# One block for the state space and the branches of a diffusion trunk, and earlier loads of two weight chunks

### What does this kernel compute?

```python
def trunk_layer(x, cvec, ctx, ...):
    sh1, sc1, gt1, sh2, sc2, gt2 = modulation(cvec, w_mod, b_mod)     # silu(c) @ w_mod + b_mod
    h = rmsnorm(x, g_norm1) * (1 + sc1) + sh1
    zin = h @ w_in
    ...
    o_attn = mla_attention(q_nope, q_rope, kn_all, kr_all, v_all) @ w_attn_out
    y_ssd, h_f, h_b = ssd_bidirectional(...)                            # chunks of 128 tokens, 16 heads
    yz = y_ssd * jax.nn.silu(zin[..., OFF_Z:OFF_XBC])
    o_ssd = rmsnorm(yz, g_ssd_norm) @ w_ssd_out
    o_conv = conformer_conv(zin[..., OFF_GLU:N_IN], ...)
    g_a, g_s, g_c = jnp.split(jax.nn.sigmoid(h @ w_gate + b_gate), N_BRANCH, axis=-1)
    x = x + gt1 * ((g_a * o_attn + g_s * o_ssd + g_c * o_conv) @ w_out)
    h2 = rmsnorm(x, g_norm2) * (1 + sc2) + sh2
    x = x + gt2 * peer(h2, w_peer_q, peer_keys, peer_u, peer_v)
```

### What was edited?

Both functions now return the programs of their engines in place of opening a block, and a new function joins them. GpSimd's start on `y` waits for a semaphore that VectorE's last sum sends; a wait for the state stores stands on VectorE ahead of the reductions of the convolution's norm. After the store of modulation chunk 9, SyncE loads up to the first branch's weights (chunks 10, 11 and `W_BR + 1`); before, it loaded chunk 10 there, and chunk 11 after the store of chunk 10. The rest of the diff is indentation.

```diff
 def ssd(K, l):
...
-    with nc.Block() as block:
-        @block.gpsimd
-        def _(pool):
+    def on_pool(pool):
...
     def on_sp(sp):
         def modulation(n):
             if n < LATE_SSD[-2]:
                 K.load_weights(sp, l, K.chunks.index(("big", W_MOD + max(n + 1, LATE_SSD[2]))) + 1)
             late.store(sp, n)
             late.load_bias(sp, l, n + 1)
             if n >= LATE_SSD[-2]:
-                K.load_weights(sp, l, K.chunks.index(("big", W_MOD + n + 1)) + 1)
+                K.load_weights(sp, l, K.chunks.index(("big", W_MOD + LATE_BRANCHES[0])) + 2)
...
     def on_dve(dve):
...
-                    y_last[(t, g)] = steps(nc.vector.tensor_tensor(yv, yv, tmp, ALU.add))
+                ins = nc.vector.tensor_tensor(yv, yv, tmp, ALU.add)
+                if u == units[-1]:
+                    ins.then_inc(S["y_summed"], 1)
+                else:
+                    y_last[(t, g)] = steps(ins)
...
+    return on_pool, on_sp, on_act, on_pe, on_dve
 
 def branches(K, l):
...
+    def on_pool(pool):
+        pool.wait_ge(S["y_summed"], 1)
         for t in range(T):
             nc.gpsimd.tensor_tensor(y[:, t, :], y[:, t, :], z[:, t, :], ALU.mult).then_inc(S["y_ready"], 1)
...
                 if LN_AFTER[br, h, m] == "mu":
                     dve.wait_ge(S["u_conv_done"], KD + 1)
+                    dve.wait_ge(S["stores"], 32 + 64)
...
+    return on_pool, on_sp, on_act, on_pe, on_dve
+
+def ssd_and_branches(K, l):
+    on_pool, on_sp, on_act, on_pe, on_dve = ssd(K, l)
+    then_pool, then_sp, then_act, then_pe, then_dve = branches(K, l)
+    with K.nc.Block() as block:
+        @block.gpsimd
+        def _(pool):
+            on_pool(pool)
+            then_pool(pool)
...
 def trunk_kernel(nc, io):
...
-        ssd(K, l)
-        branches(K, l)
+        ssd_and_branches(K, l)
```

More of the change, by code:

```diff
@@ new lines, in on_pool @@
+    def on_pool(pool):
+        late.finish(pool, LATE_SSD[0])
+        n_xw = skips = 0
+        for step, u in ssd_order():
+            if step == "MOD":
+                late.finish(pool, u)
+            if step in ("MOD", "GATE"):
+                continue
+            t, d, g = u
+            i = units.index(u)
+            if step == "AB0":
+                if i == 0:
+                    pool.wait_ge(S["dta_ready"], 1)
+                if i >= 2:
+                    K.wait_full(pool, ("YD", units[i - 2]))
+                    if n_xw:
+                        pool.wait_ge(S["xw_ready"], n_xw)
+                K.wait_taken(pool, ("xs", t, 1))
+                nc.gpsimd.tensor_tensor(h8(xdt[:, i % 2, :]), h8(xs[:, t, g * 512:(g + 1) * 512]), spread8(dt, u),
+                                        ALU.mult).then_inc(S["xdt_ready"], 1)
+            if step == "AB1" and state_of(u):
+                prev = [w for w in units[:i] if state_of(w)]
+                if prev:
+                    K.wait_full(pool, ("CS", prev[-1]))
+                else:
+                    pool.wait_ge(S["exps_ready"], 1)
+                pool.wait_ge(S["xdt_ready"], i + 1)
+                nc.gpsimd.tensor_tensor(h8(xw), h8(xdt[:, i % 2, :]), spread8(dend, u), ALU.mult).then_inc(S["xw_ready"], 1)
+                n_xw += 1
+            if step == "AB1" and skips < T and i in (0, 1, 2):
+                for j in (i,):
+                    nc.gpsimd.tensor_tensor(
+                        y[:, j, :].rearrange("p (h n) -> p h n", h=SH), xs[:, j, :].rearrange("p (h n) -> p h n", h=SH),
+                        K.row[:, R_D:R_D + SH].unsqueeze(2).to_broadcast([P, SH, SP_]), ALU.mult).then_inc(S["skip_ready"], 1)
+                skips = i + 1
@@ new lines, in on_sp, with modulation @@
+    def on_sp(sp):
+        def modulation(n):
+            if n < LATE_SSD[-2]:
+                K.load_weights(sp, l, K.chunks.index(("big", W_MOD + max(n + 1, LATE_SSD[2]))) + 1)
+            late.store(sp, n)
+            late.load_bias(sp, l, n + 1)
+            if n >= LATE_SSD[-2]:
+                K.load_weights(sp, l, K.chunks.index(("big", W_MOD + LATE_BRANCHES[0])) + 2)
+        late.load_bias(sp, l, LATE_SSD[0])
+        sp.dma_start(H, io["h0T"][bass.ds(l, 1)].rearrange("a p n -> p (a n)").rearrange("p (d n) -> p d n", d=2)).then_inc(S["ctx_loads"], 16)
+        modulation(LATE_SSD[0])
+        for step, u in ssd_order():
+            if step == "MOD":
+                modulation(u)
+            if step == "CS" and u[0] == 0:
+                K.wait_taken(sp, ("CS", u))
+                dst = io["new_state"][bass.ds(l, 1), u[1]].rearrange("a p n -> p (a n)")[:, u[2] * 512:(u[2] + 1) * 512]
+                sp.dma_start(dst, outs[:, u[2], :]).then_inc(S["stores"], 16)
+        sp.wait_ge(S["stores"], 32 + 64)
@@ new lines, in on_act, with load_sums @@
+    def on_act(act):
+        act.wait_ge(S["dt_abs"], 1)
+        nc.scalar.activation(ab, ab, ACT.Exp, scale=-1.0).then_inc(S["act_step"], 1)
+        nc.scalar.activation(A, K.row[:, R_ALOG:R_ALOG + 32], ACT.Exp).then_inc(S["act_step"], 1)
+        act.wait_ge(S["act_step"], 1)
+        nc.scalar.activation(ab, ab, ACT.Ln, bias=K.one).then_inc(S["dt_ln"], 1)
+        late.take(act, LATE_SSD[0])
+        K.wait_full(act, ("cumT", 0))
+        K.took(nc.scalar.copy(sumsT, K.bank(("cumT", 0))[0:96, 0:2 * P].rearrange("p (d n) -> p d n", d=2)), ("cumT", 0))
+        K.wait_taken(act, ("cumT", 0))
+        nc.scalar.dma_start(K.sums.rearrange("d c n -> c d n"), sumsT).then_inc(S["sums_stored"], 16)
+        def load_sums(i):
+            t, d, g = units[i]
+            src = bass.AP(tensor=K.sums.tensor, offset=(96 * d + 32 * t + 16 * d + 8 * g) * P, ap=[[0, P], [1, HG * P]])
+            nc.scalar.dma_start(seg[i % SUMS].rearrange("p a n -> p (a n)"), src).then_inc(S[f"sums_landed{i % SUMS}"], 16)
+        for t in range(T):
+            for c in range(2):
+                K.wait_full(act, ("xs", t, c))
+                K.took(nc.scalar.copy(xs[:, t, c * 512:(c + 1) * 512], K.bank(("xs", t, c))[:, :]), ("xs", t, c))
+        for g in range(SG):
+            K.wait_full(act, ("bt", g))
+            K.took(nc.scalar.copy(bt[:, :, g * SN:(g + 1) * SN],
+                                  K.bank(("bt", g))[:, 0:TOK].rearrange("p (t n) -> p t n", t=T)), ("bt", g))
+        act.wait_ge(S["sums_stored"], 16)
+        K.wait_full(act, ("xs", T - 1, 1))
+        for i in range(SUMS):
+            load_sums(i)
+        act.wait_ge(S["cum_ready"], 1)
+        nc.scalar.activation(ea, acum, ACT.Exp)
+        nc.scalar.activation(dend, dend, ACT.Exp)
+        nc.scalar.activation(etot, tot, ACT.Exp).then_inc(S["exps_ready"], 1)
+        for k in range(2 * len(units) + 1):
+            i = k // 2
+            if k < 2 * len(units):
+                t, d, g = units[i]
+                if k % 2 == 0:
+                    act.wait_ge(S[f"sums_landed{i % SUMS}"], 16 * (i // SUMS + 1))
+                for j in range(4):
+                    c = 32 * t + 16 * d + 8 * g + 4 * (k % 2) + j
+                    part = seg[i % SUMS][:, k % 2, j * P:(j + 1) * P]
+                    ins = nc.scalar.activation(part, part, ACT.Relu, scale=-1.0, bias=acum[:, c:c + 1])
+                ins.then_inc(S["decays_in"], 1)
+            if k >= 1:
+                act.wait_ge(S["decays_in"], k)
+                part = seg[(k - 1) // 2 % SUMS][:, (k - 1) % 2, :]
+                nc.scalar.activation(part, part, ACT.Exp, scale=-1.0).then_inc(S["exp_seg"], 1)
+            if k % 2 and i - 1 in LATE_UNITS:
+                late.take(act, LATE_SSD[1 + LATE_UNITS.index(i - 1)])
+            if k % 2 and i >= 2 and i + 2 < len(units):
+                K.wait_full(act, ("YD", units[i - 2]))
+                load_sums(i + 2)
+            for m in GATES_BEFORE.get(i - 2, ()) if k % 2 else ():
+                K.wait_full(act, ("gate", 0, 0, m))
+                K.took(nc.scalar.copy(early[:, m, :], K.bank(("gate", 0, 0, m))[:, 0:TOK]), ("gate", 0, 0, m))
+        late.take(act, LATE_SSD[-1])
@@ new lines, in on_pe @@
+    def on_pe(pe):
+        modulation_pe(K, pe, LATE_SSD[0])
+        pe.wait_ge(S["dta_ready"], 1)
+        K.wait_bank(pe, ("cum", 0))
+        b = K.bank(("cum", 0))
+        for t in range(T):
+            for d in range(2):
+                c = 32 * t + 16 * d
+                nc.tensor.matmul(b[:, c:c + 16], K.tri[d], aA[:, c:c + 16], start=True, stop=True)
+        K.full(nc.tensor.matmul(b[:, 96:192], K.ones, aA, start=True, stop=True))
+        K.wait_bank(pe, ("cumT", 0))
+        b = K.bank(("cumT", 0))
+        nc.tensor.matmul(b[0:96, 0:P], aA, K.tri[0], start=True, stop=True)
+        K.full(nc.tensor.matmul(b[0:96, P:2 * P], aA, K.tri[1], start=True, stop=True))
+        for t in range(T):
+            for c in range(2):
+                K.wait_bank(pe, ("xs", t, c))
+                for k in range(4):
+                    mm = nc.tensor.transpose(K.bank(("xs", t, c))[:, k * P:(k + 1) * P],
+                                             xbc[:, 4 * c + k, tokens(t, 2)], K.ident)
```

(253 more changed lines are left out.)

418 lines of the change are left out of this document (81 added, 337 removed).

### Where does the old version spend its time?

One profiled execution on the slowest core, in us unless ns is written; L12 is line 12 of the kernel. 1 busy time (PEld: TensorE's weight loads), 2 busy tenths in 40 slices (PEclk: granted clock), 3 DMA queues, 4 the chain that ended last, 5 costly groups with the idle time before them and its releaser, 6 DMA issues. The chain is left out here.

```text
span 3533.0 us, 41784 instructions
## 1 busy us (share of the span) xinstructions
PE 2733.7 (77%) x15518; PEld 1227.3 (35%) x15518; DVE 2085.2 (59%) x4857; ACT 829.4 (23%) x1940; POOL 973.2 (28%) x868
## 2 busy tenths in 40 slices
PE   7999889998666556656589998999986575566654
PEld 4555656565211101111055456555642121011110
DVE  4975631167696676555469566311766957765554
ACT  1126730032322111111111266300322221111111
POOL 0000410013445444444200004000234454444442
PEclk9999999998866665565699999999987566656565
DMA  5231542339999999999942315423599999999997
GB/s 230 102 107 61 192 156 109 153 148 417 420 417 419 421 418 417 417 421 421 399 160 99 123 62 189 170 95 133 204 421 420 417 417 421 418 418 417 421 420 305
DMA packets 135067, 1022.30 MB, mean 289 GB/s; under 512 B 15296, under 2 KB 17024, under 8 KB 25292
## 3 DMA queue, kind: packets, MB, share of 16 engines
q0 software_dynamic: 110592, 805.36, 55.1%
q1 hardware_dynamic: 20400, 201.50, 14.9%
q10 hardware_dynamic: 3872, 12.78, 1.1%
HBM read 1015.48 MB, written 4.10 MB: 289 GB/s over the span
## 5 line engine op out<-in xcount | busy, mean ns | idle before, releaser
L2393 DVE CUSTOM_DVE_ANT_0 arena<-arena 128x1024 f32<-128x1024 f32 x768 | 927.5, 1225 | 555.7 <-DMA arena<-in_experts_dram,arena 552.1
L1980 POOL DMA_INDIRECT arena<-in_experts_dram,arena x768 | 866.4, 1128 | 1218.4 <-PE bank L2201 879.7
L2201 PE MATMUL bank<-arena 128*32 128x512 f32 x3072 | 648.7, 991 | 686.9 <-DVE arena L2405 686.9
L2024 ACT COPY arena<-bank 128x512 f32<-128x512 f32 x544 | 298.3, 593 | 962.4 <-PE bank L2123 936.9
L2201 PEld LDWEIGHTS bank<-arena 128*32 128x32 f32 x3072 | 110.1, 151 | 1118.0 <-DVE arena L2405 868.2
L2123 PE MATMUL bank<-hn,consts 32*32 32x512 f32 x2240 | 331.3, 763 | 0.0
L899 DVE SCALAR_TENSOR_TENSOR arena<-arena,vec 128x399 f32<-128x399 f32 (+1 forms) x576 | 315.5, 630 | 0.0
L1003 PE MATMUL bank<-hT,arena 128*128 128x384 f32 x896 | 293.1, 490 | 10.0 <-PEq L662 10.0
L1685 PE MATMUL bank<-hT,arena 128*128 128x384 f32 x768 | 255.7, 487 | 0.0
L1003 PEld LDWEIGHTS bank<-hT,arena 128*128 128x128 f32 x896 | 171.6, 192 | 129.4 <-issue 12.9
L1852 DVE TENSOR_TENSOR arena<-bank,arena 128x384 f32<-128x384 f32 x32 | 17.9, 558 | 299.9 <-PE bank L1685 299.9
(11 more groups left out here) (273 smaller groups left out, 2828.0 us busy)
## 6 DMA issues: line engine op xcount, KB each, us to landing
arena<-in_w_big_dram SPq DMA_DIRECT2D x84, 2048.0 KB, 9.3
arena<-sums_scratch ACTq DMA_DIRECT2D x24, 512.0 KB, 4.9
arena<-in_experts_dram,arena POOLq DMA_INDIRECT x768, 15.0
arena<-mod_scratch SPq DMA_DIRECT2D x8, 1024.0 KB, 12.7
arena<-in_w_uq_dram SPq DMA_DIRECT2D x6, 768.0 KB, 4.5
arena<-in_w_ukv_dram SPq DMA_DIRECT2D x2, 1024.0 KB, 4.8
arena<-in_h0T_dram SPq DMA_DIRECT2D x2, 1024.0 KB, 5.6
out_new_state_dram<-arena SPq DMA_DIRECT2D x8, 256.0 KB, 3.2
```

Of the source, the lines that this page charges most:

```text
L1980: nc.gpsimd.indirect_dma_start(row(k), None, io["experts"], bass.IndirectOffsetOnAxis(ap=ei[:, t % 2, column(t, n):column(t, n) + 1], axis ...
L2024: K.took(nc.scalar.copy(spread_h[:, SPREAD_PLACES[place], c * 512:(c + 1) * 512], K.bank(name)[:, :]), name)
L2201: mm = nc.tensor.matmul(K.ps[ACC[c]][32 * a:32 * a + 32, :], Z[:, j % 2, a, 28 - 4 * r:60 - 4 * r], rw[:, D + c * 512:D + (c + 1) * 512], ...
L2393: nc.vector.tensor_tensor_reduce(out=U_rows, in0=U_rows, in1=spread_h[:, SPREAD_PLACES[spread_places()[n_use][0]], :], scale=1.0, scalar=0 ...
```

### What were the times without the change?

| | before |
|---|---|
| median of three runs | 3536.9 us |
| the profiled execution's own time | 3535.32 us |
| its span in the trace | 3533.0 us |
| PE busy | 2733.7 us (77%) |
| DVE busy | 2085.2 us (59%) |
| POOL busy | 973.2 us (28%) |
| ACT busy | 829.4 us (23%) |
| moved by DMA | 1022.30 MB, mean 289 GB/s |
| mean granted TensorE clock | 0.803 |

### Did it help?

Run time went down by 0.55%.

The changed kernel took 3523.43 us (median of five runs, 3517.2 to 3524.87), the kernel before 3537.34 us in the five runs taken with it (3536.66 to 3546.28). The medians lie 13.9 us apart. The ratio, which goes by all the runs, is 0.9945 with a 95% interval of 0.9935 to 0.9956: faster by 0.55%, some 19 us. Two of the five runs before were near 3546 us, so the two figures differ; against the 23 runs of the kernel before that were taken with the experiments, at a median of 3542.2 us, the gain is 18.8 us, and this text goes by the ratio.

A forecast was written before the change was run, and what follows sets the result against it. TensorE was taken as the bound, held up by late weights: 9.4 us plus some 3 us, less 1.5 to 2 us, left 10.5 us a layer, 21 us over both layers, for 3516 us, range 3508 to 3530.

The forecast's parts named there:

- the meeting of the engines: Between state space and branches: TensorE's pause comes from late weight loads, not from this; no size of its own.
- The earlier start: First branch after the state space: weights there in time, branches begin near 451.5 in place of 460.93, 9.4 us.
- The clock: First branch, 460.93 to about 467: half clock behind the pause loses some 3 us, which come back without it.
- What was taken off: Behind the earlier start: estimated 1.5 to 2 us lost to first gates, reductions and the state space's later sums.
- The way to the other side: End of state space: sums queue behind three chunks, some 10 us later, pause returns, about 3540 us; no separate chance.
- The sum: Both layers' gains of 10.5 us reach the kernel's end: 21 us, for 3516 us.

The follow-up runs named there:

- changed, sums first: The changed kernel, with SyncE holding the two extra chunks back until the last unit's sums have landed; 3522.5 us, ratio 0.9944.

### Why was the prediction right, and which sizes were off?

**The cause.** The gain comes from the two weight chunks that are sent earlier, not from joining the blocks. With the early loads alone, the blocks left apart, the kernel took 0.9950 of the time before, with both parts of the change 0.9945, intervals overlapping (0.9933 to 0.9966 and 0.9935 to 0.9956); with the joined block alone it took 0.9999 (0.9990 to 1.0008). Before, TensorE ended the state space at 449.37 us and stood until 455.31 for the last modulation's weights, whose load was started at 447.05. With all loads started at 431.00, behind the one of modulation chunk 10, it doesn't wait for them, and no more does it in the second layer. The prediction said that the loads were late and not the meeting of the engines, and put the gain at 21 us, for 3516 us; 3523.43 us was measured, 0.55% or some 19 us by the ratio, 13.9 us by the medians of five runs each.

The terms below are read from one trace of each kernel, in both layers, from the start of chunk 10's load to the second branch's first transposition of `y`, by when the changed stretch is over. Over that stretch the changed kernel was 7.2 us faster in the first layer and 10.8 in the second, 18.0 in all.

**The earlier start, predicted as 9.4 us a layer.** Counted from the start of chunk 10's load, the first branch began 5.6 us earlier in the first layer (32.00 to 26.36) and 10.2 in the second (33.94 to 23.75). The first layer's term was too large: the prediction let the state space end when it had ended before, and it ended 4.0 us later (26.0 us after that load in place of 22.0). How that came is told under the sum.

**The clock, predicted as 3 us a layer.** Right in the first layer, somewhat less in the second: the first three groups of the branch's matmuls, which began at a granted clock of 0.50 (1.2 GHz) before and of 1.00 (2.4 GHz) after, take 15.75 us in place of 18.76, and in the second layer 15.75 in place of 18.0. With the pause merely filled with unread matmuls, loads and blocks as before, they took 15.72 in the first layer and the kernel 0.9979 of its time (0.9970 to 0.9988). That shows the clock as a price of its own: 5.0 us over the same stretches can be had without moving a load. The Trainium skill says the same of the direction: by "TensorE: Matmul & The Clock Gate", Part 1, the low clock is the default and activity of the engine releases it. These traces agree, with 1.00 ahead of the pause, 0.50 behind it, and 1.00 throughout when it is filled.

**What was taken off, 1.5 to 2 us a layer for gates, reductions and late sums.** The earlier start and the clock together gave 8.6 and 12.5 us and the stretches 7.2 and 10.8, so 1.4 and 1.7 us were lost behind the start. For the gates and reductions, which stand behind it, the size was right, but it was an estimate without a sum behind it, and to that degree luck. GpSimd's product of `y` and `z` starts with VectorE's last sum, within 0.3 us, whether the blocks are joined or not, VectorE joins the first tile only 11.3 us behind its start (468.41 less 457.08), when the first gate is open, and its reductions end at 475.0; TensorE, ready at 473.1, waits 2.08 us where it waited 1.13. This also fits with the joined block adding nothing that can be timed. Where the state space ended at about 23.5 us from chunk 10's load, the loads early in both, the branch began at 23.7 us in the joined block and at 26.0 with the blocks apart. The chain over GpSimd, ScalarE and VectorE takes about half of these 2.3 us back at the next wait (2.1 to 2.2 us against 1.1); the rest, some 2.4 us over both layers, is under the spread of the times. For the sums the sign was right. They did come late, ScalarE's wait growing from 4.04 to 7.74 and from 3.31 to 6.85 us, but that alone didn't make the state space late (it ended late in one of the two layers only), and it cost nothing that can be timed: with the extra chunks held back until the sums had landed the wait fell to 3.68 and 3.42 us, and the kernel's time stayed the same, at a ratio of 0.9944.

**The way to the other side** was that the sums would queue behind all three chunks, 10 us late. ScalarE's wait for them grew by 3.7 us in the first layer: they were through while the second chunk was still moving, and didn't stand behind the third.

**The sum.** By the traces the two stretches gave 7.2 and 10.8 us, 18.0 in place of 21; the term that was mis-sized is the earlier start in the first layer, 5.6 in place of 9.4 us. The trace of the changed kernel shows how that state space came to end late. These are matmuls of its last units, three of the first layer and one of the second:

```profile
439.60 1.97 PE L1575 MATMUL bank<-arena 128*128 128x64 f32 x16 [2.48 <-DVE arena L1637]
...
447.28 1.10 PE L1575 MATMUL bank<-arena 128*128 128x64 f32 x8 [1.90 <-DVE arena L1637]
...
450.02 3.65 PE L1575 MATMUL bank<-arena 128*128 128x64 f32 x16 [0.38 <-DVE arena L1637]
```

```profile
2189.85 3.65 PE L1575 MATMUL bank<-arena 128*128 128x64 f32 x16 [2.48 <-DVE arena L1637]
```

In both layers TensorE waits 2.48 us for VectorE at the same place. In the second layer the granted clock then fell at once (3.65 us for the sixteen; 0.50 from 2191 to 2195), TensorE was busy without a break while the late sums came, and the state space ended at 23.5 us. In the first layer the clock stayed at 1.00 (1.97 us), TensorE ran out of work, stood for VectorE, which waited for the late sums (TensorE was busy for 0.38 of the 2 us from 445 to 447), and only then did the clock fall, to 0.50 from 449 to 455, so that the last units ran at half speed: 26.0 us. Six kernels were traced (before, changed and four variants), with two layers each. In nine of these twelve state spaces the clock fell early, and they ended at 23.3 to 23.6 us whether the sums were late or not. In the first layers of the kernel before and of the joined block alone the sums were in time and the clock was low for a shorter while or not at all: 22.0 and 21.6 us. By these twelve, late sums cost some 4 us where the clock holds and nothing where it falls first. The former was seen in one trace, against a first layer before that was itself 1.4 us sooner than most, and why the clock held there is open.

### What carries over to other kernels?

When a profile shows an engine waiting for weights right behind a meeting of the engines, first ask when the load was started, and which free buffer it could have had earlier; the meeting itself can cost nothing that the times show, when another chain starts at the same moment with or without it. A pause of TensorE costs its own length and then the slow restart, here about 3 us behind a pause of 6. A load that is sent earlier takes bandwidth from the small transfers then under way, so look which of them somebody waits for; here ScalarE's wait for one grew from 4.04 to 7.74 us.

### What did the runs show of the hardware?

A small transfer beside large ones is slowed by sharing, not by queueing. From the DMA packets of the first layer (half a megabyte of sums on ScalarE's queue, chunks of 2.1 MB on SyncE's):

```
kernel                first to last packet of the sums   chunks queued on SyncE's queue when the sums were issued
before                434.2 to 438.4 us (4.2 us)         1
changed               436.4 to 444.2 us (7.8 us)         3
changed, sums first   437.1 to 441.0 us (3.9 us)         1
```

With three chunks queued the sums were through when some 4 MB of the chunks' 6.3 MB had moved. The Trainium skill, "DMA: Bandwidth & Descriptors", section "Queues, rings and completion order", states that each DMA engine takes turns between its queues packet by packet; the trace agrees, since the sums neither passed the chunks nor waited for the third.

A wait as short as the new one, 2.08 us, was followed by a granted clock of 0.58 (477 to 480 us), and the group of matmuls behind it took 6.56 us where a group takes 5.32. It isn't always so: behind the wait of 2.48 us before 439.60 in the same trace the clock stayed at 1.00.

The same code ran at another clock in two executions: at 26 to 30 us, in the first norm, the granted clock was 1.00 in the trace before and 0.63 in the trace after, as these windows show, the first of the kernel before, the second of the changed one:

```profile
26.00:30.00 4.00, 3.33 (x60) 2.85 (x55) 2.50 (x6) 0.00 (x0) 0.00 (x0) 1.00 1.01 311
```

```profile
26.00:30.00 4.00, 4.00 (x45) 3.43 (x35) 2.46 (x6) 0.00 (x0) 0.00 (x0) 0.63 0.85 323
```

Such places make up most of the 2.1 us by which the changed kernel was late ahead of its change. The 23 runs of the kernel before lie 11 us apart, so a difference of 10 us between two profiled spans is read stretch by stretch, from a common mark.
